# Where the first half of a projection stands among the router's last products

## The edit

In TensorE's program the last turn of the router's loop (`t == NT + 1`) made the transposes of the last tile of h, then row block 0 of the first projection (`ple_project(0, (0,))`), then the router's products of that tile; row block 1 stood behind the loop. Now the router's products stand directly behind the transposes, and both row blocks of the projection behind the loop. The instructions, their operands and their count stay the same; only their order on TensorE changes. The signal to ScalarE that the projection is done is given, as before, by the last instruction of row block 1.

```diff
@@ -2515,8 +2515,6 @@
                     pe.wait_ge(s_xl, 4 * NT)
                     p_transpose(0)
                     p_transpose(1)
-                if t == NT + 1:
-                    ple_project(0, (0,))
                 if t < NT:
                     zb = 4 - 2 * (t % 2)
                     if t == 1:
@@ -2540,7 +2538,7 @@
                     last.then_inc(s_rl, 1)
 
 
-            ple_project(0, (1,))
+            ple_project(0)
             pe.wait_ge(s_hT, 2 * NT)
             p_transpose(2)
             ple_project(1)
```

## The program it belongs to

```python
def hier_route(h, w_coarse, b_coarse, w_fine, b_fine):
    lc = (h @ w_coarse).astype(jnp.float32) + b_coarse.astype(jnp.float32)
    grp = jnp.argmax(lc, axis=-1).astype(jnp.int32)
    ...
    lf = jnp.einsum('nd,gde->nge', h, w_fine).astype(jnp.float32) + b_fine.astype(jnp.float32)
    ...
    tv, ti = lax.top_k(lf, TOP_K)
    wts = g1 * jax.nn.softmax(tv, axis=-1)
    ...

    # finish_layer
    h = rms_norm(x, lp['g_ffn']).reshape(B * T, D)
    idx, wts = hier_route(h, lp['w_coarse'], lp['b_coarse'], lp['w_fine'], lp['b_fine'])
    x = x + moe_ffn(h, idx, wts, lp['w_e_gate'], lp['w_e_up'], lp['w_e_down']).reshape(B, T, D)
    gate = jax.nn.sigmoid(rms_norm(x, lp['g_ple']) @ lp['w_ple_gate'])
    return x + gate * (p @ lp['w_ple_proj'])
```

## Where the time went without the edit

| what | value |
|---|---|
| time before, median of 3 runs | 1229.09 us (1227.13 to 1232.12) |
| profiled execution, its own time | 1228.11 us |
| its span | 1226.3 us |
| TensorE (PE) busy | 1185.9 us, 97% |
| VectorE (DVE) busy | 968.3 us, 79% |
| ScalarE (ACT) busy | 702.1 us, 57% |
| GpSimd (POOL) busy | 417.9 us, 34% |
| mean granted clock of TensorE | 0.994 |
| chain that ended last, share of PE | 69% |

### One profiled run, no edit

How to read it: one execution, slowest core, us unless ns; L and a number is a source line. 1 busy time by engine, 2 the same in 40 slices (tenths; PEclk the granted TensorE clock), 3 DMA queues, 4 the chain that set the end, 5 groups by cost and what they waited for, 6 DMA issues and landing times.

```text
span 1226.3 us, 17761 instructions
## 1 busy us (share of the span) xinstructions
PE 1185.9 (97%) x6056; PEld 986.8 (80%) x6056; DVE 968.3 (79%) x970; ACT 702.1 (57%) x853; POOL 417.9 (34%) x401
## 2 busy tenths in 40 slices
PE   7999998999999999899999999999999999999998
PEld 5888987788788887578888888888888888886886
DVE  4222976687796767789999999999999999997772
ACT  4321315555581214378777777777787778776331
POOL 2110007665141000234445444543544454352210
PEclk9999999999999999899999999999999999999999
DMA  6995211101248752499999999999999999994962
GB/s 232 307 254 153 61 73 69 70 35 42 98 166 275 228 172 95 146 348 398 392 375 377 374 378 369 377 379 373 384 396 398 393 405 402 394 379 170 312 224 82
DMA packets 94753, 323.61 MB, mean 264 GB/s; under 512 B 34010, under 2 KB 47522, under 8 KB 65904
## 3 DMA queue, kind: packets, MB, share of 16 engines
q1 hardware_dynamic: 84480, 305.12, 68.9%
q0 software_dynamic: 10224, 17.85, 3.9%
HBM read 292.71 MB, written 49.73 MB: 279 GB/s over the span
## 4 chain that ended last, share of the span: by engine, by line
PE 69%; DVE 9%; ACT 5%; POOL 3%; issue 2%; DMA 1%; SPq 0%; DVEq 0%; POOLq 0%; ACTq 0%
PE ps L499 20%; PE ps L501 19%; PE ps L500 19%; PE ps L2191 4%; ACT mem L1256 1%; POOL mem L963 1%; PE ps L2493 1%; PE ps L2539 1%; DVE mem L1694 1%; PE ps L2373 1%; DVE mem L1603 1%; POOL mem L991 1%; PE ps L2292 1%; PE ps L2569 1%; PE ps L505 1%
## 5 line engine op out<-in xcount | busy, mean ns | idle before, releaser
L464 DVE TENSOR_TENSOR whl<-mem,whl 128x2048 fp32r<-128x2048 f32 x203 | 464.0, 2288 | 27.4 <-ACT whl L1387 20.2
L499 PE MATMUL ps<-whl,ahl 128*128 128x512 f32 x1104 | 434.9, 394 | 1.8 <-DVE ahl L464 0.8
L1387 ACT ACTIVATE whl<-mem 128x2048 fp32r<-128x2048 f32 x198 | 379.9, 1919 | 95.8 <-PE ps L501 95.6
L501 PE MATMUL ps<-whl,ahl 128*128 128x512 f32 x1104 | 423.8, 384 | 0.0
L500 PE MATMUL ps<-whl,ahl 128*128 128x512 f32 x1104 | 423.2, 383 | 0.0
L499 PEld LDWEIGHTS ps<-whl,ahl 128*128 128x128 f32 x1104 | 208.5, 189 | 44.0 <-issue 5.0
L501 PEld LDWEIGHTS ps<-whl,ahl 128*128 128x128 f32 x1104 | 207.6, 188 | 42.2
L500 PEld LDWEIGHTS ps<-whl,ahl 128*128 128x128 f32 x1104 | 208.3, 189 | 38.2
L1081 POOL DMA_INDIRECT y_rows<-mem x35 | 94.5, 2699 | 289.1 <-DVE mem L2046 288.3
L1076 POOL DMA_INDIRECT mem<-h_rows,mem x36 | 101.2, 2811 | 43.7 <-POOL mem L1125 30.1
L499 PE MATMUL ps<-whl,hhl 128*128 128x512 f32 x268 | 104.5, 390 | 0.9 <-DVE hhl L464 0.9
(11 more groups left out here) (261 smaller groups left out, 1399.7 us busy)
## 6 DMA issues: line engine op xcount, KB each, us to landing
mem<-in_w_e_gate SPq DMA_DIRECT2D x66, 1024.0 KB, 7.4
mem<-in_w_e_up SPq DMA_DIRECT2D x66, 1024.0 KB, 7.3
mem<-in_w_e_down SPq DMA_DIRECT2D x66, 1024.0 KB, 7.8
x_parts<-ahl SPq DMA_DIRECT2D x9, 1024.0 KB, 7.6
ahl<-x_parts SPq DMA_DIRECT2D x9, 1024.0 KB, 4.8
mem<-in_x_prompt SPq DMA_DIRECT2D x16, 512.0 KB, 5.3
x_rows<-mem SPq DMA_DIRECT2D x14, 512.0 KB, 5.1
mem<-x_rows SPq DMA_DIRECT2D x56, 128.0 KB, 3.1
```

Of the source, the lines that this page charges most:

```text
L464: return which.tensor_tensor(out, full, hi.bitcast(F32), ALU.subtract)
L499: nc.tensor.matmul(out, act_hi, whl[:, 0, w_at], start=first, stop=False)
L501: return nc.tensor.matmul(out, act_lo, whl[:, 0, w_at], start=False, stop=last)
L1387: nc.scalar.activation(whl[:, 0, slot * CH:(slot + 1) * CH], raw[c], ACT.Copy).then_inc(s_mhi, jobs)
```

## Forecast, written ahead of the run

It took single hand-overs, not TensorE work, as the bound: the earlier selection only waits and the projection's later end adds 0.4 us (0.03%), between -0.5 and +1, giving 1229.4 us, range 1226.5 to 1232.5.

## Timing with the edit

New time over old: 1.0022, so close to no change.

| | before | after |
|---|---|---|
| median, 20 runs each | 1227.38 us | 1228.99 us |
| lowest to highest | 1223.19 to 1232.12 | 1226.07 to 1234.10 |
| profiled execution, its own time | 1228.11 us | 1227.21 us |
| its span | 1226.3 us | 1225.4 us |
| its mean granted clock | 0.994 | 0.995 |

The ratio is 1.0022, with a 95% interval of 1.0011 to 1.0032: some 2.7 us slower. The medians in the table differ by less, 1.61 us (1.0013), the means by 2.06 us (1229.58 and 1227.53). The two profiled executions stand the other way round by 0.9 us.

What follows compares the result with a forecast made beforehand.

Steps and rivals of the forecast that it cites:

- no change to speak of: Whole kernel: time within 0.5% of before, chance 0.92; faster by over 0.5% 0.03, slower 0.05.
- the sum: Whole kernel: earlier selection only waits, later projection end is inherited; net +0.4 us, 0.03% of the time.
- the hand-over that eats the gain: Ahead of the prefix products: transpose of p, its load issued at 486.35, runs at 489.30; ones ready at 488.36 already.
- the term of 0.4 us for the later projection: First projection, behind the router's products: ends near 484.7 instead of 484.33, passed on down the chain as +0.4 us.
- clock full at once: Low end of the range for the chain behind the projection: -0.5 us, against +0.4 expected and +1 at most.
- a selection 1.4 us earlier: Routing selection: starts some 1.4 us earlier because the router's products end near 481.1 instead of 482.54.
- near 481.1: End of the last tile's router products, about half of them at the lower clock, twice 1.87 us; before 482.54.
- the clock as a fixture of the stretch: Clock 0.56 over 477.6 to 480.7: the router's products, moved there, pay for it instead of the first half projection.
- strongest way to slower: Idle ahead of the router's products keeps the clock low through all eight projection instructions: 4 us late, 1233 us; slower 0.05.

Runs made afterwards that it cites:

- filler kernels: The change plus one or two useless dense products in the hole ahead of the last router products, against the kernel before: 1229.54 us (ratio 1.0016) and 1228.11 us (1.0009).
- second trace of the changed kernel: Profile from running the change alone once more, no edit, beside the kernel before: 1230.47 us against 1227.23, ratio 1.0019.

## Looking back

### Why the prediction was right on "no change to speak of" and wrong on the sum

**The main cause of the measured outcome.** Before, half of the first projection ran on TensorE while ScalarE copied the last transposes of h. The change leaves this hole of 0.74 us empty and puts all of the projection behind the router's products. Time is lost in two ways. First, the projection ends later at the same clock. Behind it in TensorE's and the queue's order follow its store, the load of the next tile of p, the transpose of that tile, and the prefix products (the selection's ones times triangular matrices, from which VectorE builds the table of slots). Counted from the start of the router's products of the last tile but two (the mark), that load is issued at 15.03 us instead of 14.03, both at full clock. In a fit over 150 runs of all kernels the changed one (32 runs) is 1.58 ± 0.37 us above the old one (58 runs) at equal mean clock. Second, its mean granted clock is 0.99425 ± 0.00033 instead of 0.99574 ± 0.00025, worth 0.00149 x 831 = 1.24 us by the slope of the same fit. The two make up the 2.8 us between the means (1229.94 and 1227.13), as they must by the way the fit is made. With a quarter of the projection back in the hole both were gone within the error (ratio 0.9994, interval 0.9977 to 1.0011). With useless dense products there, one or two, the loss at equal clock stayed (1.68 and 1.85 us, each ± 0.5) while the clock rose to 0.99525 ± 0.00035 and 0.99633 ± 0.00026. The rise with two is far beyond the error of the changed kernel's 0.99425 ± 0.00033, that with one is twice the error of the difference. So useful work in the hole removed both losses, and useless work only that of the clock.

**Right: the hand-over that eats the gain.** The prediction said that the selection would be ready earlier and only wait longer, since a transpose of p, fed by a load behind the store of the first projection, stands ahead of the prefix products. The trace after shows it: the selection's ones were ready at 483.95, the load was issued at 483.94, the transpose ran at 486.91, and VectorE sat idle for 1.89 us until the prefix products came. What the prediction left out is that VectorE has work of its own behind the ones: before, it lasted until 490.48 and the prefix products were read at 490.61, so the old order waited for them by only 0.1 us, and the end of VectorE's own work stood beside the hand-over as a limit. The forecast of a time within 0.5% and of a small loss holds: 1.0022, 1228.99 us against 1229.4 forecast. But that closeness is partly luck: the forecast was worked out from a median before of 1229.09, which over 20 runs was 1227.38, so a loss of 0.03% was forecast and 0.22% measured, outside noise (interval 0.11% to 0.32%).

**Wrong: the term of 0.4 us for the later projection.** It was worked out from one trace in which the clock was low (0.56) in the very stretch, and set an end at a partly full clock after the change against an end that had already paid for the low clock. At full clock on both sides the load of p is 1.0 us later (14.03 and 15.03). That the prediction took a gain of 0.5 us for the case "clock full at once" is the same slip with the opposite sign: the order before gets the full clock too. Simple counting would have given most of it: at full clock the half projection takes 1.72 us, and the router's products start only 0.82 us earlier without it, so some 0.9 us of it cost no time; the change gives this overlap up. The forecast of a selection 1.4 us earlier was too large for the same reason: at full clock on both sides the ones come 0.73 us earlier. There is a slip in the sum too: sixteen router instructions from 478.55 with half of them at twice the time end at 481.36 and not near 481.1, which makes the 0.4 us a 0.6.

**Wrong: the clock as a fixture of the stretch.** The prediction placed the router's products "in that stretch" as if the low clock came at a set time. It does not. The profile knows two levels, full (2.4 GHz) and half of it (1.2 GHz, 0.50 in its figures; 0.56 is a stretch that holds some of both). In the first 28 us from the mark, the clock was low in three of eight traces: from about 6 to 10 us in one (the kernel before), from 8 to 15 in another and from 10 to 14 in a third (both with the changed order). The Trainium skill ("TensorE: Matmul & The Clock Gate", Part 1) says that the window over which the chip judges activity is free-running and does not restart with the kernel; by that, low stretches in different places of the same program are to be expected, and the traces here agree. That dense work in the hole matters is shown by the mean clock with filler put there. Where in the program the changed kernel loses its clock is not shown: the timed runs list one mean clock each, and the eight traces have low stretches elsewhere too. One lies from about 29 us to 33 or 38 us from the mark, still ahead of the experts, in four of them (the kernel before, the changed one, the one with a quarter in the hole, and the old order with the later transpose of p); where it lasts longest, in three of them, the way from the read of the prefix products to the first expert's turn takes 42.5 to 42.7 us instead of the 40.6 us of the filler kernels. Its 2 us are as much as the whole effect, and the prediction had no term for it. Another lies 650 us behind the mark in five traces, all of kernels with the whole projection behind the router's products; whether that is chance is not shown.

**Right in kind: the strongest way to slower.** The prediction named it as the clock low through the router's products and all eight projection instructions, for 4 us. The second trace of the changed kernel is that case: 2.78 us and 6.26 us for the two groups instead of 1.98 and 3.68, and the read of the prefix products 3.35 us later than in the first trace, 2.69 us later than in the trace before, where 4 us was forecast. That execution took 1234.03 us. The prediction gave this case no weight in its sum; it belonged into the expected value. The low clock cost less in the trace of the kernel before: its read of the prefix products stood at 19.97 us, against about 18.3 at full clock (the load at 14.03, and the 4.26 us that lie between the load at 486.35 and the read at 490.61 in its trace), so 1.7 us.

**What stays open.** The traces show 1.0 us of the loss at equal clock; the runs give 1.58 ± 0.37. The rest is not beyond the error, and no run isolates it. With the transpose of p moved behind the prefix products the loss at equal clock was 0.49 ± 0.52 us, 1.1 us less than with the change alone with an error of 0.6; that fits the hand-over as its cause, but is not clear of nothing. Whether the mean clock falls in the stretch around the hole or in a later one is open, as said above. One useless product should not lose more than two by mean time (1229.21 and 1228.48); the clock explains that within the error.

### What to carry to other kernels

Before a piece of work is moved out of the way of a critical chain, ask whether it ran in a hole of that chain: then the chain gains only its overhang, and the piece loses all its overlap. Here the chain gained 0.82 us at its start and the piece ended 1.00 us later. As much of the piece as the hole holds ahead of the chain's work (a quarter, 0.9 us for 0.74), the rest behind, avoided the loss; that it beats the old order is not shown (1226.67 ± 0.78 against 1227.13 ± 0.26). Price both orders at the same granted clock; where one trace has a low stretch, take the durations at full clock from another part or another trace, and count the low clock as a chance for each order, not as a place.

### What the runs showed of the hardware that was not expected

The clock fell although TensorE was never idle for longer than about 0.8 us in the stretch: ahead of the fall in the second trace of the changed kernel lay transposes and products of 36 columns with holes of 0.51 and 0.74 us between them. In the trace of the kernel before it fell earlier, some 6 us from the mark, behind the same kind of work and a hole of 0.51 us alone; so the hole that the change leaves is not needed for a fall. Dense products of no use, 1.8 us of them, raised the mean clock over the runs from 0.99425 to 0.99633, and their kernel was in the mean 1.5 us faster than the changed one without them (1228.48 ± 0.42 against 1229.94 ± 0.42), although its routing stage is 0.7 us longer at full clock (20.05 against 19.31).
